# Reordering the router chain and the weight loads of a transformer layer with a 64-expert MoE

### Which function is being tuned?

```python
def _layer(x, ...):
    proj = jnp.einsum('bsd,de->bse', x, w_in)
    y_ml, y_ssm = mlstm_group(...), mamba2_group(...)
    mix = jnp.einsum('bse,ed->bsd', jnp.concatenate([y_ml, y_ssm], axis=-1), w_out)
    h = _layer_norm(ALPHA * x + mix, ln1_g, ln1_b)
    ffn = _moe(h, ...)
    return _layer_norm(ALPHA * h + ffn, ln2_g, ln2_b)

def _moe(x2d, w_router, router_bias, w_gate, w_up, w_down, ws_gate, ws_up, ws_down):
    scores = jax.nn.sigmoid(x2d @ w_router)
    choice = scores + router_bias
    grp_score = lax.top_k(choice.reshape(T, 8, 8), 2)[0].sum(-1)
    _, top_groups = lax.top_k(grp_score, 4)
    emask = ...                       # experts of the four chosen groups
    _, idx = lax.top_k(jnp.where(emask, choice, -jnp.inf), 8)
    wsel = jnp.take_along_axis(scores, idx, axis=1)
    wsel = wsel / wsel.sum(-1, keepdims=True) * 2.5
    # tokens sorted by expert and padded to blocks; for each block of one expert e:
    #   y[tok] += ((silu(xb @ w_gate[e]) * (xb @ w_up[e])) @ w_down[e]) * gate
    shared = (jax.nn.silu(x2d @ ws_gate) * (x2d @ ws_up)) @ ws_down
    return routed + shared
```

### What was edited?

- TensorE: both router products stand ahead of most of the shared expert's gate and up product; three of the eight steps of the first half's product lie between them, the second half's product lies behind the rank products. The hidden values of the shared expert are transposed in the first batch, and its down product stands behind the sixth batch (`SHARED_AFTER = 5`), where it adds to banks that the scatter has begun. The job tables are made in the middle of the first batch instead of at its end. The one-hot matrix is transposed by a bf16 product.
- VectorE: both top-k use `max` and `match_replace` in place of comparisons, a scan and products. It also takes over part of the split of h into three bf16 parts; the split goes by halves.
- ScalarE: split, copies and sigmoids in another order.
- Weights: the first expert's stand in the first ring place, loaded after the third pair of output-projection steps; the shared expert's gate and up lie where two other tensors were, and are loaded after the last transposes of the mixer's output; experts 1 to 5 wait on other events than before. `hhT`, `h_rest` and the routing's small tables have other addresses.

```diff
@@ -130,8 +131,8 @@
         bank = [ctx.enter_context(nc.psum_tensor(f"bank{i}", [P, 512], F32)) for i in range(8)]
-        shared_w = at(O_RING, SLOT)
-        slot = [at(o, SLOT) for o in (O_RING + SLOT, O_RING + 2 * SLOT, O_W, O_RING, O_XT, O_OH)]
+        shared_w = at(O_Z, KD * 512)
+        slot = [at(o, SLOT) for o in (O_RING, O_RING + SLOT, O_RING + 2 * SLOT, O_W, O_XT, O_OH)]
         xT = at(O_XT, KD, S)
         unit = [at(O_RING + i * UNIT, UNIT) for i in range(RING_U)]
...
@@ -419,9 +421,6 @@
                 sp.dma_start(unit[u % RING_U], src).then_inc(unit_full[u % RING_U], 16)
-            sp.wait_ge(mix_used, 3)
-            sp.dma_start(shared_w[:, GU], a["ws"][:, GU]).then_inc(s_shared, 16)
             number = [sp.alloc_register(f"number{q}") for q in range(2)]
...
@@ -452,23 +451,25 @@
                 for q, place in enumerate(places):
                     load(place, jobs[q], DOWN, slot_down)
-            sp.wait_ge(mix_used, 6)
+            sp.wait_ge(mix_used, 3)
             load(0, 0, GU, slot_gu)
             load(0, 0, DOWN, slot_down)
+            sp.wait_ge(misc_ready, M_Y + 8)
+            sp.dma_start(shared_w, a["ws"][:, GU]).then_inc(s_shared, 16)
+            sp.wait_ge(mix_used, 6)
+            load(1, 1, GU, slot_gu)
+            load(1, 1, DOWN, slot_down)
             sp.dma_start(at(O_NRM, 2 * D), a["ws"][:, DOWN]).then_inc(s_shdown, 16)
             sp.wait_ge(mix_used, OUNITS)
-            load(1, 1, GU, slot_gu)
-            load(1, 1, DOWN, slot_down)
             load(2, 2, GU, slot_gu)
             load(2, 2, DOWN, slot_down)
-            sp.wait_ge(sh_gu, T)
             load(3, 3, GU, slot_gu)
             load(3, 3, DOWN, slot_down)
-            sp.wait_ge(h_ready, T)
+            sp.wait_ge(h_split, 7)
+            sp.wait_ge(sh_gu, T)
             load(4, 4, GU, slot_gu)
             load(4, 4, DOWN, slot_down)
             sp.wait_ge(sh_tr, 1)
-            sp.wait_ge(h_split, 4)
             load(5, 5, GU, slot_gu)
             load(5, 5, DOWN, slot_down)
             load_pair(3, 0, None)
...
@@ -510,19 +511,13 @@
             nc.gpsimd.iota(iota, [[1, M]], base=1, channel_multiplier=0,
                            allow_small_or_imprecise_dtypes=True).then_inc(iota_ready, 1)
-            def shared_hidden(t):
+            pool.wait_ge(h_split, 1)
+            nc.gpsimd.tensor_tensor(h_rest[:, 0, :], h[:, 0, :], h_part[0][:, 0, :], ALU.subtract).then_inc(h_split, 1)
+            pool.wait_ge(h_ready, T)
+            pool.dma_start(pk, a["pk"]).then_inc(s_pk, 16)
+            for t in range(T):
                 pool.wait_ge(sh_silu, t + 1)
                 nc.gpsimd.tensor_tensor(hh[:, t, :], sg[:, t, :], hh[:, t, :], ALU.mult).then_inc(sh_hh, 1)
-            shared_hidden(0)
-            pool.wait_ge(h_split, 1)
-            nc.gpsimd.tensor_tensor(h_rest[:], h[:], h_part[0][:], ALU.subtract).then_inc(h_split, 1)
-            pool.dma_start(pk, a["pk"]).then_inc(s_pk, 16)
-            shared_hidden(1)
-            pool.wait_ge(h_split, 3)
-            nc.gpsimd.tensor_tensor(h_part[2][:], h_rest[:], h_part[1][:], ALU.subtract).then_inc(h_split, 1)
             pool.wait_ge(sh_down, 1)
             pool.dma_start(at(O_NRM, 2 * D), a["ln"][:, 2 * D:4 * D].to_broadcast([P, 2 * D])).then_inc(s_late, 16)
...
@@ -743,37 +740,25 @@
                 pe.wait_ge(misc_evac, M_H + 2 * t + 2)
                 if t == 0:
                     pe.wait_ge(s_wr, 16)
-                    pe.wait_ge(s_shared, 16)
                 else:
                     pe.wait_ge(score_ready, 1)
                 for k in range(KD):
                     mm = nc.tensor.matmul(bank[6][:, t * E:(t + 1) * E], hT[:, k, t * P:(t + 1) * P],
                                           wr[:, k, :], start=(k == 0), stop=(k == KD - 1))
                 mm.then_inc(logit_ready, 1)
-                for k in range(KD):
-                    mm = nc.tensor.matmul(bank[t][:, :], hT[:, k, t * P:(t + 1) * P], wgu[:, k, :],
+            def shared_up(t, first, last):
+                for k in range(first, last):
+                    mm = nc.tensor.matmul(bank[7 * t][:, :], hT[:, k, t * P:(t + 1) * P], wgu[:, k, :],
                                           start=(k == 0), stop=(k == KD - 1))
-                mm.then_inc(sh_gu, 1)
-            for t in range(T):
-                pe.wait_ge(sh_hh, t + 1)
-                for f in range(2):
-                    mm = nc.tensor.transpose(bank[2][:, (2 * f + t) * P:(2 * f + t + 1) * P],
-                                             hh[:, t, f * P:(f + 1) * P], ident[:])
-            mm.then_inc(sh_tr, 1)
-            pe.wait_ge(score_ready, 2)
-            pe.wait_ge(sh_hhT, 1)
-            pe.wait_ge(s_shdown, 16)
-            for t in range(T):
-                for half in range(2):
-                    for f in range(2):
-                        mm = nc.tensor.matmul(bank[4 + 2 * t + half][:, :], hhT[:, f, t * P:(t + 1) * P],
-                                              ws_down[:, f, half * 512:(half + 1) * 512],
-                                              start=(f == 0), stop=False, skip_group_check=True)
-            mm.then_inc(sh_down, 1)
+                return mm
+            router(0)
+            pe.wait_ge(s_shared, 16)
+            shared_up(0, 0, 3)
+            router(1)
+            shared_up(0, 3, KD).then_inc(sh_gu, 1)
             pe.wait_ge(s_vec, 64)
...
@@ -787,6 +772,29 @@
                 mm = nc.tensor.matmul(bank[2][0:E, 0:1], selb[:, i, :], onesb[:, 0:1],
                                       start=(i == 0), stop=(i == T - 1))
             mm.then_inc(rank_ready, 1)
+            shared_up(1, 0, KD).then_inc(sh_gu, 1)
+            def shared_hidden():
+                pe.wait_ge(tokT_read, 2)
+                for t in range(T):
+                    pe.wait_ge(sh_hh, t + 1)
+                    for f in range(2):
+                        mm = nc.tensor.transpose(bank[3][:, (2 * f + t) * P:(2 * f + t + 1) * P],
+                                                 hh[:, t, f * P:(f + 1) * P], ident[:])
+                mm.then_inc(sh_tr, 1)
+            def shared_down():
+                pe.wait_ge(sh_hhT, 1)
+                pe.wait_ge(s_shdown, 16)
+                for t in range(T):
+                    for half in range(2):
+                        for f in range(2):
+                            mm = nc.tensor.matmul(bank[4 + 2 * t + half][:, :], hhT[:, f, t * P:(t + 1) * P],
+                                                  ws_down[:, f, half * 512:(half + 1) * 512],
+                                                  start=False, stop=False, skip_group_check=True)
+                mm.then_inc(sh_down, 1)
             def token_tables():
...
@@ -861,7 +870,7 @@
                     pe.wait_ge(hidT_read, p)
                 gather(1 - v, 0)
                 if first:
-                    prefixes()
+                    shared_hidden()
                 else:
                     pe.wait_ge(hidden_ready, p)
                 for q in range(w):
@@ -876,11 +885,14 @@
                     if k == 2:
                         pe.wait_ge(gathered, p * 2 + 3)
                         gather(1 - v, 1)
+                        if first:
+                            job_tables()
                     if k == 5:
                         pe.wait_ge(gathered, p * 2 + 4)
                         for t in range(T):
-                            nc.tensor.transpose(bank[1][:, t * P:(t + 1) * P], onehot[v][:, t, :], ident[:])
+                            nc.tensor.matmul(bank[1][:, t * P:(t + 1) * P], onehotb[v][:, t, :], identb[:],
+                                             start=True, stop=True)
                         c = column(b, turn)
                         table = gate if turn is None and b < STATIC_B else gateJ
                         cols = slice(c, c + w) if turn is None else bass.ds(c, w)
...
@@ -888,11 +900,9 @@
                             tr = nc.tensor.matmul(bank[1][:, S:S + w], onehot[v][:, t, :], table[:, t, cols],
                                                   start=(t == 0), stop=(t == T - 1))
                         tr.then_inc(slotT_ready, 1)
-                if first:
-                    job_tables()
-                else:
+                if not first:
                     pe.wait_ge(ylo_ready, p * 2)
-                    scatter(0, 1 - v)
+                    scatter(0, 1 - v, turn is None and b == 1)
                 pe.wait_ge(slotT_read, p + 1)
                 pe.wait_ge(hidden_ready, p + 1)
                 for f in range(2):
...
@@ -919,6 +929,8 @@
             for b in range(FIRST_B):
                 batch(b, None, b % 2)
+                if b == SHARED_AFTER:
+                    shared_down()
             n_turns = pe.value_load(rounds[0:1, 0:1], min_val=1, max_val=6)
             with pe.Fori(0, n_turns) as j:
                 for b in range(TURN_B):
...
@@ -1020,27 +1032,30 @@
             def shared_gate(t):
```

(111 more changed lines are left out.)

### What does the profiler show before the change?

How to read it: one execution, slowest core, us unless ns; L and a number is a source line. 1 busy time by engine, 2 the same in 40 slices (tenths; PEclk the granted TensorE clock), 3 DMA queues, 4 the chain that set the end, 5 groups by cost and what they waited for, 6 DMA issues and landing times.

```text
span 857.9 us, 11348 instructions
## 1 busy us (share of the span) xinstructions
PE 780.5 (91%) x4729; PEld 447.1 (52%) x4730; DVE 280.3 (33%) x699; ACT 143.8 (17%) x247; POOL 16.6 (2%) x25
## 2 busy tenths in 40 slices
PE   6999999899999999789999999699797997996992
PEld 4888886666776445434444444244343343442440
DVE  0804943546355128531222122022121111120226
ACT  0000122123332004211111111011021111111111
POOL 1000000000000002200000000000000000000000
PEclk9999999999999999999999999799899898997997
DMA  9942442412121247888899999999999999999911
GB/s 305 387 154 101 152 160 80 147 53 95 55 94 62 99 195 295 340 357 321 359 374 424 428 424 424 428 420 429 422 426 424 427 424 426 426 421 427 422 49 49
DMA packets 26002, 246.71 MB, mean 288 GB/s; under 512 B 3568, under 2 KB 3840, under 8 KB 4704
## 3 DMA queue, kind: packets, MB, share of 16 engines
q1 hardware_dynamic: 24768, 241.31, 69.0%
q0 software_dynamic: 1184, 4.67, 1.7%
HBM read 245.06 MB, written 1.05 MB: 287 GB/s over the span
## 4 chain that ended last, share of the span: by engine, by line
PE 71%; DMA 22%; DVE 4%; issue 1%; ACT 1%; SPq 1%; POOL 0%; DVEq 0%
DMA arena<-in_we_dram 21%; PE bank L564 20%; PE bank L871 18%; PE bank L828 6%; PE bank L709 6%; PE bank L913 6%; PE bank L837 3%; PE bank L684 3%; PE bank L754 2%; DMA arena<-in_xT_dram 1%; PE bank L582 1%; PE bank L589 1%; PE bank L663 1%; PE bank L773 1%; PE bank L883 1%
## 5 line engine op out<-in xcount | busy, mean ns | idle before, releaser
L871 PE MATMUL bank<-arena 128*64 128x512 f32 (+1 forms) x1024 | 199.4, 648 | 36.7 <-DMA arena<-in_we_dram 36.7
L564 PE MATMUL bank<-arena 128*128 128x256 f32 x768 | 174.5, 383 | 0.0
L564 PEld LDWEIGHTS bank<-arena 128*128 128x128 f32 x768 | 143.5, 190 | 24.6 <-issue 6.3
L871 PEld LDWEIGHTS bank<-arena 128*64 128x64 f32 (+1 forms) x1024 | 51.3, 131 | 121.3 <-issue 116.4
L913 PE MATMUL bank<-arena 128*64 128x512 f32 (+1 forms) x512 | 92.9, 604 | 0.7 <-issue 0.7
L828 PEld LDWEIGHTS bank<-onehotb,h_part 128*128 128x128 bf16 x1248 | 69.8, 98 | 45.1 <-issue 44.3
L1433 DVE COPY arena<-bank 64x1 f32<-64x1 f32 (+1 forms) x64 | 9.9, 155 | 234.1 <-PE bank L888 233.5
L828 PE MATMUL bank<-onehotb,h_part 128*128 128x128 bf16 x1248 | 78.7, 219 | 1.7 <-ACT arena L1053 1.5
L1452 DVE TENSOR_TENSOR y_lo<-bank,y_hi 128x512 fp32r<-128x512 f32 x50 | 34.6, 692 | 102.6 <-ACT y_hi L1075 76.4
L1053 ACT ACTIVATE arena<-bank 128x512 f32<-128x512 f32 x52 | 31.1, 597 | 162.3 <-PE bank L828 162.3
L709 PE MATMUL bank<-arena 128*128 128x512 f32 x128 | 55.7, 593 | 0.3 <-DVE arena L1152 0.3
(11 more groups left out here) (246 smaller groups left out, 546.4 us busy)
## 6 DMA issues: line engine op xcount, KB each, us to landing
arena<-in_we_dram SPq DMA_DIRECT2D x64, 2048.0 KB, 19.6
arena<-in_we_dram SPq DMA_DIRECT2D x64, 1024.0 KB, 23.2
arena<-in_wc_dram SPq DMA_DIRECT2D x12, 1024.0 KB, 16.5
arena<-in_wn_dram SPq DMA_DIRECT2D x12, 1024.0 KB, 4.8
arena<-in_wo_dram SPq DMA_DIRECT2D x8, 1024.0 KB, 4.9
arena<-in_ln_dram POOLq DMA_DIRECT2D x2, 1024.0 KB, 7.9
arena<-in_ws_dram SPq DMA_DIRECT2D x1, 2048.0 KB, 8.5
arena<-in_wgi_dram SPq DMA_DIRECT2D x2, 512.0 KB, 7.0
```

Source lines behind the costliest of these rows:

```text
L564: mm = nc.tensor.matmul(bank[n % 2][:, j * S:(j + 1) * S], wk, xk, start=(k == 0), stop=(k == KD - 1))
L871: mm = nc.tensor.matmul(bank[0][rows[q], :], hc[v][:, k, rows[q]], slot[places[q]][:, k * 512:(k + 1) * 512], start=(k == 0), stop=(k == K ...
```

### How long did it take before?

| | |
|---|---|
| median of 3 runs | 861.5 us (859.93 to 861.62) |
| the profiled execution's own time | 859.69 us |
| span of its trace | 857.9 us |
| TensorE busy | 780.5 us (91%) |
| VectorE busy | 280.3 us (33%) |
| ScalarE busy | 143.8 us (17%) |
| GpSimd busy | 16.6 us (2%) |
| DMA | 246.71 MB, mean 288 GB/s |
| mean granted TensorE clock | 0.965 of full speed |

### Faster or slower?

Faster: a run takes 1.2% less time than it did.

The changed kernel takes 850.0 us (median of 4 runs, 849.31 to 850.32) against 861.5 us (859.93 to 861.62): the ratio of the times is 0.9881, 95% interval 0.9862 to 0.9900, which is 8.6 to 11.9 us less. The ratio is not the quotient of the two medians shown; these alone differ by 11.5 us (0.9867), within the interval.

A forecast was written before the change was run, and what follows sets the result against it. TensorE's chain bounds the early batches, the fully busy DMA the late ones. Terms 9.7 + 2.5 + 0.8 = 13 us earlier DMA saturation, with 0.5 us allowed for the down product, gave 849.0 us, range 845.5 to 853.5.

The forecast's parts named there:

- The end moves as the first batches move: Expert batches: the end moves by as much as the first batches, if the ring is full when they start.
- The first gather 9.7 us earlier: Router to first gather: without the 7.1 us down product in the path, the gather starts near 348 instead of 357.72.
- Top-k from 5.7 to 3 us a half, partly hidden: Routing: match-and-replace cuts top-k from 5.7 to an estimated 3 us a half, partly hidden behind the first up product.
- The first batch 2.5 us shorter by the tables in its middle: First expert batch: job tables in its middle hide their VectorE round trip, 3 us off less 0.5 for added transposes.
- Under 1 us for the transposes in bf16: TensorE-bound batches: transposing the one-hot in bf16 gives under 1 us in all, entered as 0.8 in the sum.
- 0.5 us for the down product in the full stretch: Behind the sixth batch: the 7.1 us down product fits narrowly into TensorE's slack of about 26 us; 0.5 us allowed.
- The other side: First batches starved by late shared weights or experts 4 and 5, loads stopped 7 us: about 864 us; slower 0.04.

### Why was the prediction right, and which term of it was missing?

The prediction was 849.0 us (845.5 to 853.5), faster; measured were 850.0 us, before 861.5, ratio 0.9881 (0.9862 to 0.9900), a gain of 1.2%. **The main cause of the gain: the shared expert's down product of 7.1 us no longer stands between the router and the first gather, and the new top-k is short enough that nothing else takes its place. In the traces the first gather starts 10.1 us earlier, the sixth batch, with which the DMA becomes full and sets the pace of the rest, 13.0 us earlier, and 10.7 us of that remain at the last expert load.** With the product moved forward from behind the sixth batch to behind the second the kernel took 853.75 us (0.9931), 4.3 us more, for a sixth batch 7.0 us later. With the old top-k in the new order it took 856.03 us (0.9953), 6.2 us more. No kernel was run with the product ahead of the first gather and all else changed: its share of the 10.1 us is read from the chains before and after. Nor was the new order of weight loads, or the split of h taken from GpSimd, run by itself.

That the time came within 1 us is in part luck. Up to the sixth batch the prediction had 13.0 us and the traces show 13.0, but 1.7 us of it are a clock that the same code does not always keep (4 below), where 3 us had been put down to the tables; and 2.3 us were lost behind the sixth batch, where 0.5 had been allowed (6).

1. *The end moves as the first batches move.* Right. In eight traces the time from the start of the sixth batch to the last expert load was constant within 0.8 us for an equal number of bytes, while that start itself moved over 14.6 us.

2. *The first gather 9.7 us earlier.* Right: 23.3 us behind the end of the output projection instead of 33.4, 10.1 us. Between the end of the second up product and the first gather lay 11.8 us (345.93 to 357.72), now 0.6 (347.89 to 348.48). Of the 11.2 us between them 7.1 are the down product, 3.0 the waits ahead of it for the hidden values, their transposes and their copy (345.93 to 348.97), and 1.1 the ranks and the first one-hot matrix, which VectorE now makes while TensorE is in the second up product. Against this the second up product ends 1.1 us later, 22.7 us behind the end of the output projection instead of 21.6; the chain ahead of it now holds 1.06 us for a part of the split of h, which ScalarE does ahead of the copy to which the second router product waits.

3. *Top-k from 5.7 to 3 us a half, partly hidden.* The size was right (2.8 us), and the prediction did not say how its worth depends on the order. The new top-k alone, in the kernel before, was worth nothing (ratio 0.9991, 0.9980 to 1.0002), because the selection was there 11.8 us before TensorE had ended the down product and could use it. The old top-k in the changed kernel cost 6.2 us (856.03 us), so the rest of the change alone gave 4.0 of some 10.2 us. The reorder makes the top-k critical, and the faster top-k keeps it from being so, by 0.5 us. In the kernel before, GpSimd's subtractions held up VectorE by 2.4 us within the second half's top-k and by 3.9 us just behind its selection (last section); the new order keeps them away from both, and what they would cost in it was not run.

4. *The first batch 2.5 us shorter by the tables in its middle.* The size came out, 25.2 to 22.8 us, but not for the reason given. The tables' round trip was taken as 3 us, less 0.5 for the added transposes (0.44 in the trace). With the tables put back at the end the wait grew by 0.9 us only, and the time not measurably (850.64 us). These 3 us are one of two terms of the sum that were mis-sized; 6 has the other. The remaining 1.7 us are the granted clock: in the profiled execution before, the first batch's down product took 5.35 us with a granted clock of 0.53 in the window from 378 to 380 us, and 3.65 at 1.00 after; the same code ahead of this product gave 3.65 us in two traces of the changed kernel and its variants and 5.35 in two others. The Trainium skill, TensorE: Matmul & The Clock Gate, What's actually happening, tells of a gate that passes half of the 2.4 GHz pulses to an engine that was idle before; the trace agrees, the granted 0.50 is that half, and in the stretches read here it came behind a pause of TensorE. That the same code once keeps and once loses the clock was seen here, not explained.

5. *Under 1 us for the transposes in bf16.* The sum had 0.8 us. A batch went from 16.94 to 16.84 us, 0.1 us, and the four batches from the second to the fifth give 0.4. The transposes save 0.15 (0.37 to 0.22 us), and the small products behind them take 0.06 more (0.34 to 0.40).

6. *0.5 us for the down product in the full stretch.* This term was mis-sized, and for the wrong thing: 2.3 us were lost. The product itself costs nothing there: the DMA moved 427 GB/s in the 20 us before 460 us and 424 in the 20 us behind, and with the product in this stretch but the load of the last norm's vectors behind it, the stretch lasted 353.2 us, against 354.0 to 354.5 with neither. But that load writes to the place that the down product reads, so it moved with it, from 356 us, where the DMA had room behind it, to 463 us, where it has none. 1.05 MB at 425 GB/s is 2.5 us. With this load issued behind the last expert load the kernel took 846.84 us (0.9853), 2.4 us less. The intervals of the two ratios overlap, but the stretch from the sixth batch to the last expert load shows it, 353.2 us instead of 356.8. With the load made four times, 857.77 us (0.9971), 2.6 us for each of the three more (2.8 by the stretch). This is the loss between the 13.0 us won at the sixth batch and the 10.7 us left at the end of the stream. The prediction weighed the product that moves, but not what waits for it.

7. *The other side: the shared weights or experts 4 and 5 load late and starve the first batches, and the down product stops the stream of loads.* It did not come; for the stream see 6. In the batches up to the sixth TensorE waited for no weights; its longest waits there were 0.7 to 1.1 us, all for VectorE, ScalarE or its own issue. It waited for none before either, so the earlier loads of experts 0 and 1 are not shown to be worth anything. The 864 us given to this side came without a sum.

### What carries over to other kernels?

When a kernel runs from a stretch bound by one engine into a stretch bound by the DMA, find the moment at which the DMA becomes full: time won before it arrives at the end one to one, engine work moved behind it is free as long as the engine has slack (here TensorE was busy 286.5 of 320 us), and every byte moved behind it is paid. For each operation that a change moves, follow the semaphore that it raises: a load or a buffer that waits for it moves too. And measure the parts of a change in both orders, since a shortening that is worth nothing in the old order can be what makes the new one pay.

### What did the runs show of the hardware?

- GpSimd stops VectorE. In the kernel before, two operations of VectorE on 128x64, an addition (L1342) and a product (L1357), take 2.59 and 4.12 us. Their like for the first half take 0.22 us each. Both long ones end within 0.1 us of the end of a `tensor_tensor` of GpSimd (338.79 + 4.07 and 348.46 + 4.06 us):

```profile
338.79 4.07 POOL L521 TENSOR_TENSOR arena<-arena,h_part 128x2048 f32<-128x2048 f32 x1 [1.97 <-ACT h_part L1036]
...
340.35 2.59 DVE L1342 TENSOR_TENSOR arena<-arena,rbias 128x64 f32<-128x64 f32 x1 [2.09 <-ACT arena L1017]
...
348.46 4.06 POOL L525 TENSOR_TENSOR h_part<-arena,h_part 128x2048 bf16<-128x2048 f32 x1 [1.07 <-ACT h_part L1040]
348.49 4.12 DVE L1357 TENSOR_TENSOR arena<-arena 128x64 f32<-128x64 f32 x1
```

  The Trainium skill, SBUF — State Buffer, Who interferes with whom, states it: a VectorE instruction with two inputs in SBUF contends with a GpSimd instruction that reads SBUF for a shared pair of ports, the pair is locked for one of them at a time, and the order of issue decides which one blocks. The trace agrees. In the changed kernel GpSimd keeps one subtraction of 1024 columns (2.13 us) ahead of the first top-k, VectorE does the others itself (1.22 us for 1024 columns, 2.28 for 2048, where GpSimd took 4.06), and both top-k run undisturbed.
- A pause of TensorE can cost more than itself. In the one trace of the old top-k in the new order, 5.21 us of waiting were followed by an up product 2.8 us longer, at a granted clock of 0.50 and then 0.73.
- The first batch's down product took 3.65 us in three of the eight traces (granted clock 1.00) and 5.35 us in five (0.50 to 0.53 in 2 us of it), in both groups with code that is the same up to there. A single trace holds 1.7 us of this chance in a stretch of 23 us, so two traces should be compared in stretches with an equal clock before a difference of 2 us is put down to the code.
